# Eight convolution taps moved from TensorE to GpSimd and VectorE

## The diff under test

TensorE's eight taps are taken away, with ScalarE's diagonal matrices. For the first pair of blocks GpSimd does the eight taps (eight multiplications and seven additions of 128x512), and VectorE adds its sum; for the second pair VectorE does all 31 taps. VectorE's order changes: the convolution of the second pair is cut in two around the rotary part, the `ada_w` chunks 5 and 6 and the retention scores. Chunk 6 gets a place of its own, in the memory of the diagonals and of the squares, loaded in two halves; chunks 7, 8 and later swap the two alternating buffers and may be loaded one chunk earlier. The jobs `kl1` to `kl7` are put elsewhere in TensorE's order, `kl1` behind `wo0.3` and `kl7` behind `ms2`. The addition of the S5 skip term moves behind the `uu` copies.

```diff
 TAPS = 31
-PE_TAPS = 8
-DVE_TAPS = TAPS - PE_TAPS
+POOL_TAPS = 8
+DVE_TAPS = (TAPS - POOL_TAPS, TAPS)
 HEADS = 4
...
               10: (14, 0), 11: (14, 1), 12: (15, 0), 13: (15, 1)}
-KL_AFTER = {1: 2, 6: 3, 12: 4}
+KL_AFTER = {4: 2, 10: 3, 15: 4}
 SIDE_ADA = {0: 15, 1: 16, 2: 17, 3: 18, 4: 19, 5: 20}
-SIDE_KL = {0: 5, 3: 6}
+SIDE_KL = {2: 5, 5: 6}
 
 
 def job_order():
 
-    jobs = ["ada0", "ms0", "ada1", "axt", "ada2", "ada3", "av0", "ag0", "av1", "ag1", "ada4", "q0", "q1", "cv0", "k0", "k1",
-            "rot0", "rot1", "rot2", "rot3", "cv1", "va0", "va1", "sc0", "sc1", "sc2", "sc3", "g0", "ada5",
-            "ro0", "ro1", "ada6", "rr0", "rr1", "mu", "g1", "kl0", "var",
-            "wo0.0", "wo0.1", "ada7", "kl1", "wo0.2", "ada8", "wo0.3", "ada9", "ms1"]
+    jobs = ["ada0", "ms0", "ada1", "axt", "ada2", "ada3", "av0", "ag0", "av1", "ag1", "ada4", "q0", "q1", "k0", "k1",
+            "rot0", "rot1", "rot2", "rot3", "va0", "va1", "sc0", "sc1", "sc2", "sc3", "g0",
+            "ro0", "ro1", "ada5", "rr0", "rr1", "ada6", "mu", "g1", "kl0", "var",
+            "wo0.0", "wo0.1", "ada7", "wo0.2", "ada8", "wo0.3", "kl1", "ada9", "ms1"]
     for j in range(16):
         jobs.append(f"f1.0.{j}")
         if j in ADA_AFTER:
@@ -85,7 +85,7 @@
             jobs.append(f"ada{SIDE_ADA[b]}")
         if b in SIDE_KL:
             jobs.append(f"kl{SIDE_KL[b]}")
-    jobs += ["f2.0.0", "f2.0.1", "kl7", "f2.0.2", "f2.0.3", "ada21", "ms2", "mms"]
+    jobs += ["f2.0.0", "f2.0.1", "f2.0.2", "f2.0.3", "ada21", "ms2", "kl7", "mms"]
     jobs += [f"uu{q}" for q in range(4)] + [f"v{n}" for n in range(3)] + [f"dd{q}" for q in range(4)] + ["v3"]
...
         v_nat = big[:, 5248:6272].rearrange("p (k t) -> p k t", k=2)
-        diag = yt[:, :].rearrange("p (i m) -> p i m", i=2 * PE_TAPS)
+        pool_taps, pool_product = (v.rearrange("p (k t) -> p k t", k=2) for v in (prep[:, 768:1280], rs[:, :]))
...
 
-            return s(f"ada_in{k % 4}"), 16 * (k // 4 + 1)
+            return s(f"ada_in{k % 4}"), 16 * (k // 4 + 1) + (16 if k >= 6 and k % 4 == 2 else 0)
 
         def ada_slot(k):
 
-            place = big[:, 4096:8192] if k == 2 else ring[2][:, :] if k == 3 else adas[k % 2 if k < 22 else 1][:, :]
+            place = big[:, 4096:8192] if k == 2 else ring[2][:, :] if k == 3 else adas[k % 2 if k < 6 else (k + 1) % 2 if k < 22 else 1][:, :]
             return place.rearrange("p (k c) -> p k c", k=KT)
+
+        def ada_slab(k, slab):
+
+            if k == 6:
+                return (yt if slab < 4 else sq)[:, 512 * (slab % 4):512 * (slab % 4) + 512]
+            return ada_slot(k)[:, slab, :]
 
...
-                eng.wait_ge(s("ada_acc"), k - 1 if k < 23 else k)
+                eng.wait_ge(s("ada_acc"), k - 2 if k < 9 else k - 1 if k < 23 else k)
             eng.dma_start(ada_slot(k), ada_source(k)).then_inc(ada_in(k)[0], 16)
...
 
+            pool.wait_ge(s("rows_out"), 16)
+            pool.wait_ge(s("angle"), 16)
+            pool.wait_ge(s("amul"), 1)
+            settled()
+            weights = col("conv_w", 0, 2 * TAPS).rearrange("p (i t) -> p i t", i=2)
+            for tap in range(POOL_TAPS):
+                if tap:
+                    pool.wait_ge(s("taps"), 2 * tap - 1)
+                product = pool_product if tap else pool_taps
+                tt(product, a_pad[:, 0:2, tap:tap + T], weights[:, :, tap:tap + 1].broadcast_to([P, 2, T]), ALU.mult).then_inc(s("taps"), 1)
+                if tap:
+                    pool.wait_ge(s("taps"), 2 * tap)
+                    tt(pool_taps, pool_taps, pool_product, ALU.add).then_inc(s("taps"), 1)
+
...
+                if k == 0:
+                    pool.wait_ge(s("cvadd"), 1)
                 n_ = slice(8 * k, 8 * k + 8)
...
@@ -976,7 +996,9 @@
             ada_load(act, 5)
             for j in range(2):
                 if j:
-                    ada_load(act, 6)
+                    act.wait_ge(s("pool_step"), SCALAR_STEPS)
+                    act.dma_start(yt[:, :].rearrange("p (k c) -> p k c", k=4), ada_source(6)[:, 0:4]).then_inc(ada_in(6)[0], 16)
+                    ada_load(act, 7)
                 job_wait(act, f"ag{j}")
...
@@ -984,27 +1006,14 @@
                         table_sines(i)
                     for i in range(2):
                         table_cosines(i)
-            def diagonals(j):
-
-                act.wait_ge(s("s5_in"), 32)
-                act.wait_ge(s("pool_step"), SCALAR_STEPS)
-                if j:
-                    job_wait(act, "cv0")
-                for i in range(2):
-                    for tap in range(PE_TAPS):
-                        act.activation(diag[:, PE_TAPS * i + tap, :], ident[:, :], ACT.Copy,
-                                       scale=col("conv_w", TAPS * (2 * j + i) + tap)).then_inc(s("diag"), 1)
-
-            diagonals(0)
             for j, name in enumerate(("q0", "q1", "k0", "k1")):
                 job_wait(act, name)
                 act.activation(qk[:, 2 * j:2 * j + 2, :], ps2(name), ACT.Copy).then_inc(s("qkc"), 1)
                 if j == 0:
                     for i in (2, 3):
                         table_cosines(i)
-                elif j == 1:
-                    diagonals(1)
-            ada_load(act, 7)
+            act.wait_ge(s("tab_out_late"), 16 * 2)
+            act.dma_start(sq[:, :].rearrange("p (k c) -> p k c", k=4), ada_source(6)[:, 4:8]).then_inc(ada_in(6)[0], 16)
             for j in range(2):
...
             split_high(0)
-            s5_lags_out(1)
             ada_load(act, 10)
             split_high(1)
             squares(1, False)
...
@@ -1511,35 +1519,34 @@
                 dve.wait_ge(s("agsig"), j + 1)
                 tt(a_pad[:, 2 * j:2 * j + 2, 15:15 + T], ps2(f"av{j}"), a_sig[:, 2 * j:2 * j + 2, :], ALU.mult).then_inc(s("amul"), 1)
 
-            def convolve(j, first, end):
-
+            def convolve(j, first, end, resumed=False, kept=False):
+
+                before = TAPS - DVE_TAPS[j]
                 for tap in range(first, end):
                     for i in (2 * j, 2 * j + 1):
-                        w = col("conv_w", TAPS * i + PE_TAPS + tap)
-                        src = a_pad[:, i, PE_TAPS + tap:PE_TAPS + tap + T]
+                        w = col("conv_w", TAPS * i + before + tap)
+                        src = a_pad[:, i, before + tap:before + tap + T]
                         run = partial[:, T * (i % 2):T * (i % 2) + T]
                         if tap == 0:
                             dve.wait_ge(s("amul"), j + 1)
-                            dve.wait_ge(s("conv"), 2 * DVE_TAPS * j) if j else dve.wait_ge(s("ada_acc"), EARLY_ADA + 1)
+                            dve.wait_ge(s("conv"), 2 * DVE_TAPS[0]) if j else dve.wait_ge(s("ada_acc"), EARLY_ADA + 1)
                             ts(run, src, w, col("conv_b", i), ALU.mult, ALU.add).then_inc(s("conv"), 1)
                         else:
-                            dve.wait_ge(s("conv"), 2 * DVE_TAPS * j + 2 * tap + i % 2 - 1)
-                            stt(run if tap < DVE_TAPS - 1 else conv[:, i, :], src, w, run, ALU.mult, ALU.add).then_inc(s("conv"), 1)
-
-            def add_taps(j):
-
-                dve.wait_ge(s("conv"), 2 * DVE_TAPS * (j + 1))
-                job_wait(dve, f"cv{j}")
-                tt(conv[:, 2 * j:2 * j + 2, :], conv[:, 2 * j:2 * j + 2, :], ps2(f"cv{j}"), ALU.add).then_inc(s("cvadd"), 1)
+                            dve.wait_ge(s("conv"), 2 * DVE_TAPS[0] * j + 2 * tap + i % 2 - 1)
+                            so_far = conv[:, i, :] if resumed and tap == first else run
+                            to_sbuf = tap == DVE_TAPS[j] - 1 or kept and tap == end - 1
+                            stt(conv[:, i, :] if to_sbuf else run, src, w, so_far, ALU.mult, ALU.add).then_inc(s("conv"), 1)
 
             dve.wait_ge(s("pool_const"), 7)
             gated(0)
-            convolve(0, 0, DVE_TAPS)
+            convolve(0, 0, 13)
             gated(1)
             ada_mod(4)
-            convolve(1, 0, DVE_TAPS // 2)
-            add_taps(0)
-            convolve(1, DVE_TAPS // 2, DVE_TAPS)
+            convolve(0, 13, DVE_TAPS[0])
+            dve.wait_ge(s("conv"), 2 * DVE_TAPS[0])
+            dve.wait_ge(s("taps"), 2 * POOL_TAPS - 1)
+            tt(conv[:, 0:2, :], conv[:, 0:2, :], pool_taps, ALU.add).then_inc(s("cvadd"), 1)
+            convolve(1, 0, 19, kept=True)
             dve.wait_ge(s("const_in"), 64)
             dve.wait_ge(s("tab_out_late"), 16 * 2)
             for j in range(4):
@@ -1552,14 +1559,17 @@
                 tt(tbb, ps2(f"rot{j}"), sin_t.unsqueeze(1).broadcast_to([P, 2, T]), ALU.mult).then_inc(s("rope"), 1)
                 dve.wait_ge(s("rope"), 3 * j + 2)
                 tt(qq, ta, tbb, ALU.add).then_inc(s("rope"), 1)
-            add_taps(1)
+            dve.wait_ge(s("conv"), 2 * DVE_TAPS[0] + 2 * 19)
             ada_acc(5)
+            ada_acc(6)
+            dve.wait_ge(s("ada_acc"), EARLY_ADA + 3)
             for hd in range(4):
```

(63 more changed lines are left out.)

## What the kernel has to compute

```python
def _mixer_conv_retention(h, w_in, conv_w, conv_b, cln_g, cln_b, w_out):
    a_val, a_gate, q, k, v, g = jnp.split(h @ w_in, splits, axis=-1)
    a = a_val * jax.nn.sigmoid(a_gate)
    a = lax.conv_general_dilated(a, conv_w[:, None, :], window_strides=(1,), padding='SAME',
        dimension_numbers=('NWC', 'WIO', 'NWC'), feature_group_count=MIX_A)   # 31 taps, 512 channels
    a = jax.nn.silu(_layernorm(a + conv_b, cln_g, cln_b))
...
    r = _head_rmsnorm(_retention_bidir(q, k, v)).reshape(bsz, seq, RET_WIDTH)
    r = jax.nn.silu(g) * r
    return jnp.concatenate([a, r], axis=-1) @ w_out

def first_block(...):
    for layer in range(2):
        mod = (silu(c) @ ada_w[layer] + ada_b[layer])    # 6 * 1024 columns for each layer
        shift_m, scale_m, gate_m, shift_f, scale_f, gate_f = jnp.split(mod, 6, axis=-1)
        h = _rmsnorm(x, norm_g[layer, 0]) * (1.0 + scale_m) + shift_m
        x = x + gate_m * mixer(h)                        # layer 0: above; layer 1: S5
        h = _rmsnorm(x, norm_g[layer, 1]) * (1.0 + scale_f) + shift_f
        x = x + gate_f * (square(relu(h @ w_fc1[layer])) @ w_fc2[layer])
```

## Where the time went without the edit

| what | value |
|---|---|
| median of three runs | 1213.38 us (1210.53 to 1223.66) |
| the profiled execution's own time | 1216.5 us |
| its span in the profile | 1214.6 us |
| TensorE (PE) busy | 1171.8 us, 96% |
| VectorE (DVE) busy | 829.9 us, 68% |
| ScalarE (ACT) busy | 543.2 us, 45% |
| GpSimd (POOL) busy | 335.7 us, 28% |
| PE / DVE / POOL busy, 60 to 160 us | 99.2 / 79.8 / 44.6 us of 100 |
| PE / DVE / POOL busy, 160 to 200 us | 34.1 / 29.8 / 33.5 us of 40 |

### One profiled run, no edit

How to read it: one execution, slowest core, us unless ns; L and a number is a source line. 1 busy time by engine, 2 the same in 40 slices (tenths; PEclk the granted TensorE clock), 3 DMA queues, 4 the chain that set the end, 5 groups by cost and what they waited for, 6 DMA issues and landing times.

```text
span 1214.6 us, 23372 instructions
## 1 busy us (share of the span) xinstructions
PE 1171.8 (96%) x10176; PEld 1103.5 (91%) x10176; DVE 829.9 (68%) x954; ACT 543.2 (45%) x678; POOL 335.7 (28%) x524
## 2 busy tenths in 40 slices
PE   6999998999998988999999999999999999999998
PEld 6887787999998877999999998898899999999998
DVE  6997678766589588747986433758985566666633
ACT  3361233553233453436554333466488535543431
POOL 7108379987789036300000001000000031000000
PEclk9899998999998999999999999999999999999999
DMA  9997698999996655463745446444243354545541
GB/s 345 392 333 267 229 305 284 313 358 359 355 375 232 256 171 189 156 216 140 276 141 207 180 167 208 139 144 175 99 139 140 139 205 143 207 158 191 197 154 66
DMA packets 114757, 265.75 MB, mean 219 GB/s; under 512 B 7248, under 2 KB 10976, under 8 KB 114528
## 3 DMA queue, kind: packets, MB, share of 16 engines
q1 hardware_dynamic: 83056, 196.21, 45.5%
q10 hardware_dynamic: 25328, 47.07, 11.2%
q0 software_dynamic: 6272, 20.98, 5.3%
HBM read 249.30 MB, written 14.94 MB: 218 GB/s over the span
## 4 chain that ended last, share of the span: by engine, by line
PE 81%; DMA 9%; DVE 6%; issue 2%; SPq 2%; ACT 1%; POOL 0%; DVEq 0%; ACTq 0%
PE bank L2026 80%; DMA ada_slot<-in_ada_w 7%; DVE bank L1416 2%; DMA ring<-in_w_in 1%; DVE ring_split L1468 1%; SPq L595 1%; DVE rstd L1426 1%; SPq L596 1%; DVE ada_acc L1416 0%; DVE bank L1413 0%; PE bank L2589 0%; SPq L635 0%; ACT L892 0%; DVE h_in L1444 0%; DVE big L1589 0%
## 5 line engine op out<-in xcount | busy, mean ns | idle before, releaser
L2026 PE MATMUL bank<-squares_split,ring_split 128*128 128x256 f32 x1056 | 300.6, 285 | 0.0
L2026 PEld LDWEIGHTS bank<-squares_split,ring_split 128*128 128x128 f32 x1056 | 204.6, 194 | 0.0
L2026 PE MATMUL bank<-ada_slot_split,ring_split 128*128 128x256 f32 x432 | 122.3, 283 | 0.0
L1468 DVE TENSOR_TENSOR ring_split<-ring,ada_slot_split 128x2048 fp32r<-128x2048 f32 (+1 forms) x31 | 70.1, 2264 | 55.1 <-ACT ada_slot_split L964 55.1
L2026 PE MATMUL bank<-big_split,ring_split 128*128 128x256 f32 x352 | 99.5, 283 | 0.0
L1416 DVE SCALAR_TENSOR_TENSOR bank<-ada_slot,cact,bank 128x512 f32<-128x512 f32 x120 | 90.6, 755 | 3.9
L2026 PE MATMUL bank<-big_split,ada_slot_split 128*128 128x256 f32 x296 | 84.9, 287 | 0.0
L2026 PEld LDWEIGHTS bank<-ada_slot_split,ring_split 128*128 128x128 f32 x432 | 82.9, 192 | 0.0
L1468 DVE TENSOR_TENSOR ring_split<-ring,tabw_split 128x2048 fp32r<-128x2048 f32 x22 | 50.4, 2290 | 41.3 <-ACT tabw_split L964 41.3
L964 ACT ACTIVATE ada_slot_split<-ring 128x2048 fp32r<-128x2048 f32 (+1 forms) x31 | 58.2, 1883 | 45.0 <-PE bank L2026 28.9
L846 POOL TENSOR_TENSOR y_cat<-y_cat,tmp 128x512 f32<-128x512 f32 x8 | 10.7, 1342 | 235.8 <-DVE tmp L1932 235.8
(11 more groups left out here) (489 smaller groups left out, 3808.6 us busy)
## 6 DMA issues: line engine op xcount, KB each, us to landing
ring<-in_w_fc SPq DMA_DIRECT2D x32, 2048.0 KB, 9.0
ada_slot<-in_ada_w ACTq DMA_DIRECT2D x20, 2048.0 KB, 16.4
ring<-in_w_in SPq DMA_DIRECT2D x18, 2048.0 KB, 8.3
ring<-in_w_ffn_gate SPq DMA_DIRECT2D x5, 2048.0 KB, 7.8
ring<-in_w_ffn_up SPq DMA_DIRECT2D x5, 2048.0 KB, 7.9
ring<-in_w_ffn_down SPq DMA_DIRECT2D x5, 2048.0 KB, 8.0
ring<-in_w_out SPq DMA_DIRECT2D x4, 2048.0 KB, 8.3
ring<-in_w_branch SPq DMA_DIRECT2D x3, 2048.0 KB, 7.9
```

The source lines that it names most:

```text
L1468: tt(low, whole, high.bitcast(F32), ALU.subtract).then_inc(s("w_low"), 1)
L2026: return pe.matmul(*args, skip_group_check=True, **kw)
```

## Measured

The kernel needs nearly the same time, 0.48% more.

The changed kernel takes 1220.75 us (median of 20 runs, 1214.76 to 1226.14); the kernel before takes 1213.87 us in 20 runs. The medians lie 6.9 us apart; the ratio on record is 1.0048, 95% interval 1.003 to 1.0066, which makes the changed kernel slower by about 5.8 us.

A forecast was written before the change was run, and what follows sets the result against it. TensorE was taken to set the time over the span, but not alone where the change acts. Some 5 us from the earlier load and about 1 us from lag jobs took 6 us off 1213.4 us: 1207 us, range 1198 to 1214 us.

The forecast's parts named there:

- the load that ends the stretch starts some 5 us sooner: End of the mixer: the load of the next modulation chunk, before at 165.12 us, was to start some 5 us sooner.
- about 10 us of VectorE's waiting that goes: Mixer: about 10 us of VectorE's waiting was to go.
- 6.3 us of taps: Mixer: VectorE gets eight more taps on two blocks, 16 steps at 0.394 us, 6.3 us, mostly fitting its idle time.
- 3 us of wait for GpSimd: Mixer: VectorE, done with its 46 steps at about 82 us, was to wait about 3 us for GpSimd's sum.
- moved 3.9 us more of its work ahead: End of the mixer: VectorE's 3.9 us between 161.27 and 165.12 us were to move ahead into former waiting.
- about 1 us more comes from the lag jobs put behind the norms' sums: Lag jobs placed behind the norms' sums were to gain about 1 us more.
- the S5 matrices, which I take to have slack: After its taps, GpSimd was to reach the S5 matrices some 8 us late, which slack was assumed to absorb.
- GpSimd's taps 21 us: Mixer: GpSimd's 15 operations of about 1.39 us were to take 21 us, from 63.84 to about 85 us.
- the slower end that the prediction named: Mixer: GpSimd's operations take 31 us beside VectorE's, VectorE waits 10 us longer, and the time ends at about 1217 us.

## Review

### Why the prediction was wrong

The forecast was 1207 us, 6 us faster, in a range to 1214 us; the kernel became slower, 1220.75 us. That it stayed within 1%, as the forecast held most likely, is luck: a gain larger than forecast and losses that it did not foresee nearly cancelled.

**The main cause, outright: two waits that the change brought in, each on a transfer of the S5 tables, took back more than the lighter TensorE gave.** The first is VectorE's wait of 9.02 us in the mixer for the store of the last tables, the second TensorE's wait of 8.1 us before layer 1, behind ScalarE and the load of the tables. With the first taken away (chunk 7 of the modulation matrix loaded behind the table stores) the changed kernel took 1213.28 us, with the second cut to 3.9 us (the table load no longer behind the lag job `kl7`) 1213.71 us, with both edits 1206.63 us, against 1220.75 us as it stood and about 1214 us before. So the rest of the change pays: with both edits the ratio to the kernel before is 0.9932. No run has the taps' move alone.

**The step that failed first: "the load that ends the stretch starts some 5 us sooner".** It started 1.0 us sooner, at 164.08 us. The forecast set about 10 us of VectorE's waiting that goes against 6.3 us of taps and 3 us of wait for GpSimd, and moved 3.9 us more of its work ahead; it put the earlier loading of the `ada_w` chunks at nothing, without a reason, and 9.02 us of waiting came back there. In the kernel before, 2 MB of the chunk loads stood ahead of the last 1 MB table store in ScalarE's queue, and the store landed 20.7 us after its issue, at 102.5 us, just before the rotary part began at 104.0 us. The change put 3 MB ahead of it: it took 25.6 us, to 107.1 us, while VectorE, with no TensorE to wait for, was ready at 98.1 us. With chunk 7 loaded behind the stores, and so 1 MB ahead, it took 7.9 us. The 9.02 us wait stands on the chain; with it gone the same load started at 156.1 us, 9.0 us sooner than before, and the feed-forward part began at 189.8 us instead of 200.0 us (195.7 us in another execution with the same mixer). The Trainium skill, in "DMA: Bandwidth & Descriptors", section "Queues, rings and completion order", states that on each DMA engine descriptors are consumed in ring order; by that rule a store behind loads of the same queue waits for them to be taken up first, and the three landings agree: they came 7.7, 7.6 and 6.8 us after that of the last load ahead.

**The step that failed second: "about 1 us more comes from the lag jobs put behind the norms' sums".** It cost. In the kernel before, the first S5 table was asked for at 408.58 us, early enough for ScalarE to negate it before the norm's output was due. With `kl7` behind the norm's sums it was asked for at 414.63 us and the second table landed at 423.27 us. VectorE had delivered the first input of the norm's output soon after 416.37 us, but ScalarE has the negations ahead of that output, and TensorE waited 8.1 us where it had waited 2.1 us. The same move alone, in the kernel before, made it slower by 0.68%, to 1220.48 us. The Trainium skill, in "PSUM — Partial Sum Buffer", section "Engine vs sequencer instructions", says that ScalarE's queue is strictly first in, first out; the trace agrees, with the output begun at 424.98 us, behind the negation of 423.27 us and the four small operations after it.

**GpSimd was to come some 8 us late to "the S5 matrices, which I take to have slack": little slack.** It came to them 3.9 us late (80.97 us instead of 77.11 us), but issued its last store at 405.86 us instead of 394.38 us, 11.5 us later. Its waits for TensorE's lag jobs on the way grew from 23.0 to 37.8 us (80 to 412 us); no run separates these from the taps. With the table freed of `kl7`, a wait of 3.9 us was left before layer 1, since the table then goes out right behind the load that needs that store. With both edits GpSimd's last round heads the chain, and 3.3 us of that wait stay, against 2.1 us in the kernel before.

**The terms for the engines were right or too high.** The prediction gave GpSimd's taps 21 us and VectorE 3 us of wait for their sum; they took 18.4 us, and VectorE did not wait. So the slower end that the prediction named (GpSimd's operations take half as long again beside VectorE, 31 us) did not come. VectorE's tap step took 9.49/24 = 0.395 us beside GpSimd's taps, against 0.394 us before. The 6.3 us of added taps did fit: with the later chunk load the feed-forward part began 9.0 us sooner than before, and with both edits the gain is 8.3 us, more than the 6 us forecast.

**What remains open.** Between 200 and 414 us the changed kernel won back 6 us, most of it in TensorE's waits for VectorE's modulation (5.1 us before, 1.0 us after). In the profiled executions with the table freed, with the later chunk load and with both, this stretch (from the feed-forward part's begin to ScalarE's root for the norm before layer 1) won back 1.4 to 3.8 us, so the 6 us are in part that one execution's. No run separated this gain from the other moved lag jobs.

### What to carry to other kernels

An earlier load is not free if it enters a queue ahead of a store that somebody waits for: look up what stands behind it, and who reuses that store's source memory. Before a job is moved into a gap, follow its completion through the other queues, to transfers that wait for it and to in-order engines that wait for those. When an engine is relieved, list each wait of the engine that takes over the chain and how long before its use each awaited thing landed; in the kernel before, the store landed only 1.5 us ahead of the use that waits for it.

### What was not expected of the hardware

The landing of one 1 MB store went by the last load ahead of it in its queue: it came 6.8 to 7.7 us after that load's landing in three kernels, and so 7.9 us after its own issue with 1 MB of loads ahead, 20.7 us with 2 MB, 25.6 us with 3 MB. GpSimd's multiplication of 128x512 by a broadcast column took 1.04 us, its addition in place of two tensors 1.28 us, and VectorE's fused step took 0.395 us beside them, 0.394 us in the kernel before. The idle time of 9.02 us in VectorE's record was put down to "issue", which here hid a wait for a transfer.
